# Three jobs of a recurrent scan placed elsewhere in each turn of its schedule

## The edit

In the table, the state steps 1 to 8 each take the place ahead of their own: step 2 stands where step 1 stood, and so on to step 8, and step 8's former place is empty. Step 1 now runs right behind the Y product of its own turn, through the stage that the last turn already used for early steps (it waits for what the step reads). The last token job goes from behind F 0 to ahead of it, behind the loop of level products (Z 14). The bonus goes from the end of the list at K 0 to its front, ahead of lora 2, power 1 and step 9. No work is added or taken away.

```diff
@@ -2963,15 +2963,15 @@
 def woven_stages():
 
 
-    at = {("M", 0): [("square", 0), ("step", 1), ("lora", 0)], ("N", 0): [("sums", 0), ("step", 2), ("small", 0)],
-          ("I", 0): [("root", 0), ("step", 3)], ("M", 1): [("step", 4), ("tok", 0)], ("N", 1): [("step", 5)],
-          ("I", 1): [("lora", 1), ("step", 6), ("decay", 0)], ("M", 2): [("tok", 1), ("step", 7)],
-          ("N", 2): [("tok", 2), ("step", 8)], ("I", 2): [("tok", 3), ("power", 0), ("decay", 1)],
-          ("K", 0): [("lora", 2), ("power", 1), ("step", 9), ("bonus", 0)],
+    at = {("M", 0): [("square", 0), ("step", 2), ("lora", 0)], ("N", 0): [("sums", 0), ("step", 3), ("small", 0)],
+          ("I", 0): [("root", 0), ("step", 4)], ("M", 1): [("step", 5), ("tok", 0)], ("N", 1): [("step", 6)],
+          ("I", 1): [("lora", 1), ("step", 7), ("decay", 0)], ("M", 2): [("tok", 1), ("step", 8)],
+          ("N", 2): [("tok", 2)], ("I", 2): [("tok", 3), ("power", 0), ("decay", 1)],
+          ("K", 0): [("bonus", 0), ("lora", 2), ("power", 1), ("step", 9)],
            ("K", 1): [("step", 10), ("spread", 0), ("power", 2), ("ystate", 0), ("tilde", 1), ("tilde", 0), ("ysum", 0)],
           ("K", 2): [("lora", 3), ("tilde", 4), ("tilde", 5)], ("Z", 1): [("rate", 0)],
           ("Z", 2): [("rate", 1), ("keys", 0)], ("Z", 4): [("power", 3), ("keys", 1)], ("Z", 6): [("ksum", 0)],
-          ("Z", 8): [("alpha", 0)], ("Z", 10): [("tilde", 3)], ("Z", 12): [("alpha", 1)], ("F", 0): [("tok", 4)], ("F", 1): [("ymean", 0)],
+          ("Z", 8): [("alpha", 0)], ("Z", 10): [("tilde", 3)], ("Z", 12): [("alpha", 1)], ("Z", 14): [("tok", 4)], ("F", 1): [("ymean", 0)],
           ("F", 2): [("ycentre", 0)], ("E", 1): [("tilde", 2), ("tilde", 6), ("tilde", 7)], ("E", 2): [("yvar", 0), ("gsmall", 0)],
            ("B", 1): [("groot", 0)],
           ("P", 2): [("yspread", 0)], ("B", 2): [("yout", 0)], ("Y", 0): [("yout", 1), ("yout", 2)]}
@@ -3062,6 +3062,8 @@
         if k < 0:
             return first if (name, i) == ("M", 0) else ()
         todo = weave.get((name, i), [])
+        if k < DT - 1 and name == "Y":
+            todo = [("own_step", 1)] + todo
         if k == DT - 1:
             own = [("own_step", n) for n in EARLY.get((name, i), ())]
             todo = own + todo if name == "Y" else todo + own
@@ -3148,6 +3150,8 @@
             return k + 1 < DT
         if stage in ("begin_z", "begin_w", "begun"):
             return k >= DT - 1
+        if stage == "own_step":
+            return k >= 0
         return 0 <= k < DT if stage in TURN_STAGES else k >= 1
 
 
```

## The program it belongs to

```python
def step(S, inp):
    w_t, k_t, v_t, kk_t, kka_t = inp[:5]
    S = (S * w_t[:, :, None, :]
         - jnp.einsum('bhij,bhj->bhi', S, kk_t)[..., None] * kka_t[:, :, None, :]
         + v_t[..., None] * k_t[:, :, None, :])
    y = jnp.einsum('bhij,bhj->bhi', S, inp[5]) if emit else None
    return S, y
...
bonus = (jnp.sum(r * k_sum * r_k.astype(jnp.float32), axis=-1, keepdims=True) * v).reshape(B, L, D_MODEL)
return ((yn + bonus) * g).astype(dtype) @ wo
```

## Where the time went without the edit

| | before |
|---|---|
| median of 3 runs | 2780.82 us (2776.3 to 2780.9) |
| profiled execution, its span | 2780.72 us, 2778.9 us |
| TensorE busy | 2629.9 us (95%) |
| VectorE busy | 1795.6 us (65%) |
| ScalarE busy | 1204.2 us (43%) |
| one turn, 1399.6 to 1458.5 us: TensorE, VectorE, ScalarE busy | 52.17, 48.23, 36.95 us |
| granted TensorE clock in that turn | 1.00 |

### Its profile

How to read it: one execution, slowest core, us unless ns; L and a number is a source line. 1 busy time by engine, 2 the same in 40 slices (tenths; PEclk the granted TensorE clock), 3 DMA queues, 4 the chain that set the end, 5 groups by cost and what they waited for, 6 DMA issues and landing times. The chain is left out here.

```text
span 2778.9 us, 66765 instructions
## 1 busy us (share of the span) xinstructions
PE 2629.9 (95%) x29396; PEld 2282.4 (82%) x29396; DVE 1795.6 (65%) x2853; ACT 1204.2 (43%) x1885; POOL 31.8 (1%) x46
## 2 busy tenths in 40 slices
PE   8999989999999999788888889999999999999998
PEld 4977989999998799577777777788887776788887
DVE  6666875654557875688888867745567546576632
ACT  5227443222223744555566545432334547444421
POOL 0011000000000000000000000000000000000000
PEclk9999989999999999899999999999999999999999
DMA  7420324433442333300011121655522110222332
GB/s 271 137 92 24 105 72 133 133 122 129 129 141 65 125 101 114 113 13 28 28 39 36 32 67 53 220 174 190 178 92 76 47 61 10 87 94 99 97 91 85
DMA packets 87699, 271.10 MB, mean 98 GB/s; under 512 B 9378, under 2 KB 13602, under 8 KB 87332
## 3 DMA queue, kind: packets, MB, share of 16 engines
q1 hardware_dynamic: 84004, 259.24, 28.6%
q10 hardware_dynamic: 3456, 8.39, 0.9%
HBM read 251.34 MB, written 16.25 MB: 96 GB/s over the span
## 5 line engine op out<-in xcount | busy, mean ns | idle before, releaser
L771 DVE TENSOR_TENSOR weights_low<-raw_weights,weights_high 128x1024 fp32r<-128x1024 f32 (+2 forms) x299 | 332.1, 1111 | 586.6 <-ACT weights_high L725 585.8
L725 ACT ACTIVATE weights_high<-raw_weights 128x1024 fp32r<-128x1024 f32 (+2 forms) x299 | 288.5, 966 | 813.6 <-PE psum L269 793.7
L269 PE MATMUL psum<-mixed_high,weights_high 128*128 128x384 f32 (+2 forms) x1240 | 326.9, 340 | 10.4 <-ACT pool_u L1375 4.9
L269 PE MATMUL psum<-mixed_low,weights_high 128*128 128x384 f32 (+2 forms) x1240 | 322.8, 339 | 3.7 <-DVE mixed_low L1944 2.7
L269 PE MATMUL psum<-mixed_high,weights_low 128*128 128x384 f32 (+2 forms) x1240 | 325.2, 339 | 0.0
L269 PEld LDWEIGHTS psum<-mixed_high,weights_high 128*128 128x128 f32 x1240 | 224.9, 189 | 15.9 <-issue 7.7
L269 PE MATMUL psum<-mlp_in_high,weights_high 128*128 128x512 f32 x592 | 231.8, 392 | 3.7 <-DVE weights_low L771 3.1
L269 PEld LDWEIGHTS psum<-mixed_low,weights_high 128*128 128x128 f32 x1240 | 225.0, 189 | 8.4 <-DVE mixed_low L1944 4.6
L269 PE MATMUL psum<-mlp_in_high,weights_low 128*128 128x512 f32 x592 | 230.7, 390 | 0.0
L269 PE MATMUL psum<-mlp_in_low,weights_high 128*128 128x512 f32 x592 | 228.5, 390 | 2.1 <-DVE mlp_in_low L1357 2.1
L269 PEld LDWEIGHTS psum<-mixed_high,weights_low 128*128 128x128 f32 x1240 | 225.8, 189 | 1.9
(11 more groups left out here) (659 smaller groups left out, 5412.6 us busy)
## 6 DMA issues: line engine op xcount, KB each, us to landing
raw_weights<-in_mlp_w SPq DMA_DIRECT2D x104, 512.0 KB, 4.4
mod_space<-in_ada SPq DMA_DIRECT2D x56, 512.0 KB, 3.7
pool_u<-in_ada SPq DMA_DIRECT2D x56, 512.0 KB, 3.8
raw_weights<-in_w_up SPq DMA_DIRECT2D x44, 512.0 KB, 3.2
raw_weights<-in_mlp_w SPq DMA_DIRECT2D x48, 256.0 KB, 3.5
work<-in_ada SPq DMA_DIRECT2D x21, 512.0 KB, 5.1
raw_weights<-in_w_down SPq DMA_DIRECT2D x16, 512.0 KB, 3.5
raw_weights<-in_w_in SPq DMA_DIRECT2D x12, 512.0 KB, 4.0
```

What stands on the lines that cost most here:

```text
L269: last = nc.tensor.matmul(out[:, a, :] if wide else out, weights, x[:, at, t0:t1], start=first, stop=final)
L725: nc.scalar.activation(halves_of(ph, j)[0], raw_of(ph, j), ACT.Copy).then_inc(high.sem, 1)
L771: nc.vector.tensor_tensor(lo, raw_of(ph, j), hi.bitcast(F32), ALU.subtract).then_inc(split.sem, 1)
```

## Measured

The edit hardly moved the run time (+0.2%).

The kernel with the change took 2784.52 us (median of 20 runs, 2780.25 to 2791.3) beside 2780.05 us before (20 runs); the ratio is 1.002, with a 95% interval of 1.0014 to 1.0026. By that ratio, which is estimated from all the runs and is not the quotient of the two medians, it is some 5.6 us more, against a forecast of 6.3 us less and outside the range.

A forecast was written before the change was run, and what follows sets the result against it. TensorE's turns were taken as held by short waits for ScalarE and VectorE; gains of 4.2 us (token job) and 2.1 us (early step against bonus) sum to 6.3 us off 2780.8, so 2774.5 us, 8 in 10 between 2768.5 and 2780.5.

The forecast's parts named there:

- The last token job: Ahead of the first F product: two F products cover ScalarE's copy; 0.53 us in each of 8 turns, 4.2 us gained.
- The bonus: Ahead of the third rate: fills the rate product's 0.5 us wait but bares step 9 to 10; nothing gained by itself.
- The free slot that was not free: Turn start: step 1's product falls into the 0.7 us wait for ScalarE's copy of Y; later steps' waits keep their places.
- What the early step was to win: VectorE ahead of the scan: 0.47 us of step operations leave; against the bared round trip, 0.3 us in 7 turns, 2.1 us.
- The rival that was named: Bonus multiply delays steps 9 and 10 by 0.68 us, F copies eat token gain; about 2786 us; slower by over 0.2%: 0.08.

## Afterwards

### Why the prediction was wrong

The main cause of the 0.2% is the early state step. With the steps put back in their old places and the other two moves kept, the kernel took 1.0001 times the time of before (0.9989 to 1.0013); with all three moves it took 1.0023 on the same chip, and with only the bonus put back still 1.0020.

- **The free slot that was not free.** The forecast put step 1 into the 0.7 us in which TensorE waits for ScalarE's copy of Y, at no cost. This is the step that failed. TensorE's instructions come late in the dense stretch around Y, so it stops there for reasons other than the copy. With the early step the wait for the copy did shrink, from 0.70 to 0.24 us a turn, but the other stops between the copy of Y and the second group's M grew from 0.20 to 0.73 us, and that stretch took 6.10 us a turn instead of 5.64 us (24 and 29 turns without half clock, from five traces each). Over the six turns that were pooled this is 0.46 x 6 = 2.8 us. In one turn the early step itself was cut in two by a stop of 1.49 us. Where no stop fell into the stretch the slot was free: in the third turn of a second execution of the changed kernel it took 5.25 us, as in that turn of before. That the place matters and not only the order of the steps is borne out by a kernel in which nothing was moved: four idle products of the same size behind Y made it 1.0014 times as long (1.0004 to 1.0024), though the stretch itself grew by only 0.2 us a turn in its one trace, and its clock was lower too (0.9779 against 0.9788).
- **The clock was left out.** The forecast has no term for TensorE's clock; the turn of before that it was made from had 1.00 throughout. In one turn with the early step TensorE was busy for 3.25 us of 5 us, and the next 6 us ran at 0.50. The trace of the change has 23.9 us at 0.50 in the scan, the two of before none and 3.4 us. One trace proves little here, as the kernel with the token job alone moved, the fastest, has 10.2 us. On one chip the clock of 12 to 29 runs was 0.9771 on average with the change, 0.9785 before, 0.9767 with the bonus put back and 0.9787 with the steps put back, so it goes with the early step. 0.0014 of 2785 us is 3.8 us at most. With the bonus alone moved the trace, that of its slowest run, also had 23.9 us at half clock (average 0.9786 against 0.9792), so the early step is not the only thing that can bring it.
- **What the early step was to win.** The forecast kept 0.3 us in 7 turns, since step 8 leaves the full stretch of VectorE. From M of the second group to K that won nothing: 12.76 us before and after. TensorE is held there by ScalarE's copies of the token jobs, which come one behind the other whether step 8 stands between them or not: behind its former place TensorE now waits 0.28 us a turn for such a copy. It does help in one place, when the bonus is moved as well: from K to the state product the time was 5.41 us with the bonus moved alone and 5.02 us with both.
- **The bonus.** The forecast saw that the multiply ahead of step 9 bares the way to step 10, and set it against gains. With both moves it is 0.22 us in six turns and 0.69 us in the last, 2.0 us lost where 2.1 us of gain had been forecast for the two together. Moved alone it costs 0.60 us a turn, and the kernel took 1.0015 times as long. The wait that it was to fill, 0.5 us ahead of the rate product, it did fill; the rate product came no earlier (with the bonus alone moved, 19.16 us behind the copy of Y in the third turn, as before), since it waits for the same copy of ScalarE's in either order.
- **The last token job.** Right, in mechanism and nearly in size: 0.47 us a turn from the end of the level loop to the copy of E (5.36 us against 5.83 us) in seven turns and 0.14 us in the first, which has no mean product; 3.4 us where 4.2 us had been forecast. Alone it gave a ratio of 0.9991 (0.9982 to 1.0001).
- **The rival that was named.** It let the bonus delay steps 9 and 10 by 0.68 us a turn and the copies of F eat the token job's gain. The delay is real (0.60 us) when the bonus moves alone, but putting the bonus back hardly changed the whole, and the token job's gain was not eaten. That its time, 2786 us, was near the measured 2784.5 us is luck: another part cost the time.

Sum for the whole change: -3.4 us (token job) + 2.0 us (K to the state product) + 2.8 us (start of six turns) + up to 3.8 us (clock) = up to 5.2 us; measured were 1.002 on one chip and 1.0023 on the other, 5.6 and 6.4 us.

What stays open: the stops and the clock cannot be parted, since the stops are also what makes TensorE thin ahead of a fall. A filler product in the same wait brought the average clock back to that of before (0.9791 and 0.9792), but the kernel still took 1.0014 times as long (1.0005 to 1.0023), and as the filler itself ran past the wait, this does not part them either. Why the stops grow by 0.5 us for eight matmuls and eight weight loads more was not settled either. An estimate from the instruction packets around the start of one turn, one of 256 instructions every 3.6 to 4.1 us, is 0.22 to 0.26 us for these 16 instructions, about what the idle products added and half of what the early step did. And the stops sit at the borders of such blocks (the last section), which fall at the same count of matmuls before and after, within one: in two turns into M, behind the wait, before, and into the early step, ahead of it, after. No run shifted the borders, so how much of the 0.46 us is their place by chance is not shown.

### What to carry to other kernels

A wait in the profile is a free slot only if the engine's own stream is on time there; where idle time that ends on "issue" stands next to the wait, work put into it can cost more than it covers. For work that is moved to win anything, it must also leave a place where it was the limit: step 8 left a place that ScalarE's copies set, and nothing was won. And where a reorder shifts TensorE's idle time together, the granted clock of several runs has to be read beside the waits of one trace.

### What the runs showed of the hardware

Instruction supply is visible in these traces. The page of the profile shows 185 packets and 3.03 MB in the instruction queue, 16 KB each, and between 1455 and 1472 us, the end of one turn and the start of the next, four of them:

```profile
q8 instruction: 4, 0.07, 2.0%
```

Of the 19 stops of TensorE over 0.4 us between 1210 and 1660 us that cut a run of one line's products in the kernel after, 17 ended 1.2 to 1.6 us behind the landing of such a packet; of the 22 in the kernel before, 19 did. At a moment picked at random there the last landing is that long ago in 7 cases of 100. The packet in the turn shown above landed at 1466.71 us (start 1465.40 us, 1.31 us), and the stop inside step 2 ended at 1468.18 us. The 17 stops also lie whole blocks apart: where the level loop does not stand between two of them, TensorE's weight loads, matmuls and semaphore instructions from one to the next number 255, 512, 1535 to 1537, 1793 or 2048, each within one of a multiple of 256. The Trainium skill, page "Runtime: NRT & Kernel Launch", section "Instruction fetch mechanics", says that each engine's instructions are refilled in 16 KiB blocks of 256 by a DMA queue of their own, and that the cost of a block's border is mostly hidden. The 16 KB and the 256 agree with this trace; that the cost is mostly hidden does not hold here, where the stops were up to 1.85 us long.
